# Moving one weight split and one PSUM copy into the MLA head loop, and transposing x one token tile at a time

### What is the reference?

```python
# start of the first block: norm of x, then the projections
hn = rms_norm(h, attn_norm[layer])
q, k, v = jnp.split(hn @ moba_w_qkv[layer], 3, axis=-1)
...
# hybrid mixer: causal attention over 8 heads, q and k of 96, v of 128
s = (jnp.einsum('bqhd,bkhd->bhqk', qn, k_nope)
     + jnp.einsum('bqhr,bkr->bhqk', qr, k_rope)).astype(jnp.float32) * scale
s = jnp.where(mask[None, None], s, -jnp.inf)
p = jax.nn.softmax(s, axis=-1).astype(v.dtype)
return jnp.einsum('bhqk,bkhv->bqhv', p, v)
...
yg = (y.reshape(b, S, D_SSD) * jax.nn.silu(z))      # z: 1024 columns of the input projection
y_ssd = rmsnorm(yg, ssd_norm_w)
return jnp.concatenate([y_ssd, y_mla], axis=-1) @ w_out
```

### What was edited?

In the MLA head loop ScalarE now splits unit `U_OUT + 1` after the exponentials of head 1, and VectorE splits it after the maximum of head 1; before, both did it after the loop, with `U_OUT + 2`. VectorE's copy of the second half of z moves from behind the maximum of head 2 to behind that split, so ahead of the maximum of head 2. At the start, the transposes of x go one token tile after the other, each behind its own load, where before they waited for both loads and went pair by pair. The helper `transposes` was there already.

```diff
@@ scalar: mla_heads
                 for h in range(HM):
                     head_exp(h0 + h, h, lambda b: bank(b, SEG), scale)
+                    if h == 1:
+                        splits(U_OUT + 1)
                     if h:
                         p_copy(h0 + h - 1, h - 1)
@@ vector: mla_heads
                     head_max(h0 + h, h, bank(h % 2, SEG), scale)
-                    if h == 2:
+                    if h == 1:
+                        splits(U_OUT + 1)
                         dve.wait_ge(z_half, 1)
                         V.tensor_copy(z[:, :, 512:D], ps[:, 4:6]).then_inc(z_raw, 1)
                     if h == 3:
@@ tensor: start
-            for t in range(TT):
-                pe.wait_ge(x_landed[t], 16)
-            for c in range(CT):
-                for t in range(TT):
-                    ins = T.transpose(ps[:, TBANK[c // 2], (c % 2) * S + t * P:(c % 2) * S + (t + 1) * P],
-                                      x[:, t, c * P:(c + 1) * P], ident[:])
-                if c % 2:
-                    ins.then_inc(tr_done, 1)
+            transposes(x, [(x_landed[t], 16) for t in range(TT)])
             for _ in range(10):
                 T.transpose(ps[:, 3, 0:P], x[:, 1, 0:P], ident[:])
```

### What does the profiler show before the change?

One profiled execution on the slowest core, in us unless ns is written; L12 is line 12 of the kernel. 1 busy time (PEld: TensorE's weight loads), 2 busy tenths in 40 slices (PEclk: granted clock), 3 DMA queues, 4 the chain that ended last, 5 costly groups with the idle time before them and its releaser, 6 DMA issues.

```text
span 1230.8 us, 19962 instructions
## 1 busy us (share of the span) xinstructions
PE 1198.2 (97%) x7963; PEld 1089.2 (88%) x7963; DVE 828.5 (67%) x1113; ACT 598.0 (49%) x789; POOL 71.1 (6%) x106
## 2 busy tenths in 40 slices
PE   8999999999999999999998999999999999999997
PEld 7897899999888889999988999997988888999996
DVE  6676778877767769777665755447886876554545
ACT  5545543444544555344456343436756755444433
POOL 9100011110000001111000000000000000000000
PEclk9999999999999999999999999999999999999999
DMA  7633598888363258888644555554551053555560
GB/s 248 221 128 109 213 338 306 304 270 291 126 206 105 101 196 313 295 301 277 223 137 153 190 189 174 183 172 151 173 201 69 11 205 127 185 193 176 176 211 35
DMA packets 143241, 236.38 MB, mean 192 GB/s; under 512 B 6358, under 2 KB 106951, under 8 KB 143175
## 3 DMA queue, kind: packets, MB, share of 16 engines
q1 hardware_dynamic: 130402, 196.73, 47.3%
q0 software_dynamic: 10400, 37.77, 8.7%
q10 hardware_dynamic: 2372, 0.96, 0.3%
HBM read 234.37 MB, written 1.05 MB: 191 GB/s over the span
## 4 chain that ended last, share of the span: by engine, by line
PE 91%; DVE 4%; ACT 3%; issue 1%; DMA 0%; SPq 0%; ACTq 0%; DVEq 0%
PE ps L1779 14%; PE ps L1781 13%; PE ps L1780 13%; PE ps L1854 10%; PE ps L1856 10%; PE ps L1858 10%; PE ps L1791 2%; PE ps L1793 2%; PE ps L1792 2%; PE ps L1943 1%; PE ps L2040 1%; PE ps L1945 1%; PE ps L1944 1%; PE ps L2025 1%; PE ps L1818 1%
## 5 line engine op out<-in xcount | busy, mean ns | idle before, releaser
L1037 DVE TENSOR_TENSOR wlo<-raw,whi 128x2048 fp32r<-128x2048 f32 (+2 forms) x187 | 421.5, 2259 | 184.3 <-ACT whi L593 183.8
L593 ACT ACTIVATE whi<-raw 128x2048 fp32r<-128x2048 f32 (+2 forms) x187 | 352.5, 1888 | 244.4 <-PE ps L1858 142.6
L1779 PE MATMUL ps<-ah,whi 128*128 128x256 f32 x1392 | 396.1, 285 | 8.8 <-DVE al L1100 3.8
L1780 PE MATMUL ps<-al,whi 128*128 128x256 f32 x1392 | 394.5, 283 | 0.0
L1781 PE MATMUL ps<-ah,wlo 128*128 128x256 f32 x1392 | 394.5, 283 | 0.0
L1779 PEld LDWEIGHTS ps<-ah,whi 128*128 128x128 f32 x1392 | 267.4, 192 | 13.3 <-issue 6.9
L1780 PEld LDWEIGHTS ps<-al,whi 128*128 128x128 f32 x1392 | 267.5, 192 | 1.8
L1781 PEld LDWEIGHTS ps<-ah,wlo 128*128 128x128 f32 x1392 | 267.4, 192 | 0.0
L1854 PE MATMUL ps<-whi,hh 128*128 128x512 f32 x376 | 117.2, 393 | 0.0
L1856 PE MATMUL ps<-wlo,hh 128*128 128x512 f32 x376 | 116.2, 390 | 0.0
L1858 PE MATMUL ps<-whi,hl 128*128 128x512 f32 x376 | 115.9, 389 | 0.0
(11 more groups left out here) (394 smaller groups left out, 1660.2 us busy)
## 6 DMA issues: line engine op xcount, KB each, us to landing
stage<-in_w_ada_dram POOLq DMA_DIRECT2D x72, 512.0 KB, 7.0
raw<-in_w_up_dram SPq DMA_DIRECT2D x32, 1024.0 KB, 7.4
raw<-in_w_down_dram SPq DMA_DIRECT2D x32, 1024.0 KB, 7.8
raw<-in_ffn_w_gate_dram SPq DMA_DIRECT2D x22, 1024.0 KB, 5.2
raw<-in_ffn_w_up_dram SPq DMA_DIRECT2D x22, 1024.0 KB, 5.2
raw<-in_ffn_w_down_dram SPq DMA_DIRECT2D x22, 1024.0 KB, 4.9
raw<-in_moba_w_qkv_dram SPq DMA_DIRECT2D x11, 1024.0 KB, 7.0
raw<-in_w_in_dram SPq DMA_DIRECT2D x10, 1024.0 KB, 5.0
```

The costliest lines, as they stand in the source:

```text
L593: A.activation(whi[:, s, 0:size], raw[:, s, 0:size], ACT.Copy).then_inc(w_hi, 1)
L1037: V.tensor_tensor(wlo[:, s, 0:size], raw[:, s, 0:size], whi[:, s, 0:size].bitcast(F32), ALU.subtract).then_inc(w_lo, 1)
L1779: T.matmul(o, wmh, xh[:, c], start=(c == 0), stop=False)
L1780: T.matmul(o, wmh, xl[:, c], start=False, stop=False)
```

### How fast was the old version?

| | before |
|---|---|
| median of 3 runs | 1232.47 us (1232.44 to 1233.43) |
| the profiled execution's own time, and its span | 1232.47 us, 1230.8 us |
| busy: PE, DVE, ACT | 97%, 67%, 49% of the span |
| chain that ended last: PE, DVE, ACT | 91%, 4%, 3% |
| split of a unit, mean of 187: ACT `whi` L593, DVE `wlo` L1037 | 1888 ns, 2259 ns |
| loads of x: two of 512 KB, issue to landing, median | 4.5 us |
| granted PE clock | 0.996 of full speed |

### What was expected?

The prediction took TensorE, busy 15.32 of 16 us in the head loop, to leave no slack for the delay: 1232.47 + 3.3 (head loop) - 0.2 (start) = 1235.6 us. It predicted 1235.5 us, range 1234.0 to 1236.4.

### Faster or slower?

The edit cost 0.58% of the run time.

| | before | changed |
|---|---|---|
| median | 1232.84 us (20 runs) | 1237.04 us (20 runs) |
| lowest to highest | 1232.13 to 1233.72 us | 1234.17 to 1247.51 us |
| profiled execution, its time and span | 1232.47, 1230.8 us | 1238.66, 1237.0 us |
| granted PE clock of the profiled execution | 0.996 | 0.993 |

The ratio is 1.0058, 95% interval 1.0037 to 1.0079. It is a ratio of means: the record has 37 executions of the changed kernel, the 20 of the table among them, with a mean of 1239.92 us. In the median the changed kernel is slower by 4.2 us. The spread is as much of the result as the median. The kernel before stays within 1.6 us; the changed one goes over 13 us, with 6 of its 20 executions above 1245 us. Its execution at 1234.17 us had a mean granted clock of 0.998, those at 1247 us one of 0.984. (The granted clock is the share of full speed at which TensorE was allowed to run.)

A forecast was written before the change was run, and what follows sets the result against it.

The forecast's parts named there:

- The delay of the head loop: MLA heads: the maximum of head 2 starts 3.3 us later, TensorE has nothing else to run, later heads cannot catch up.
- The wait priced only by its length: MLA heads, TensorE waiting for head 2: cost 3.3 us, all on the path, with no term for the clock.
- No spread foreseen: Whole kernel: 1235.5 us forecast, range 1234.0 to 1236.4, with part of the delay perhaps won back.
- The start: Transposes of x at kernel start: ten end at about 7.4 us against 7.58, only the first pair counts, 0.1 to 0.2 us saved.
- What was taken away: One whi and one wlo split near 978 us: the 2.29 us of VectorE are off the path, gain 0.
- The rival: Head loop hides the wait; the removed 2.29 us of VectorE held up the output projection: 1230.0 us; chance of faster 0.02.

### Why was the prediction wrong?

The prediction was 1235.5 us, range 1234.0 to 1236.4; the measured median is 1237.04 us. The direction was right and the size too small.

**Main cause of the outcome.** In the loop over the attention heads, VectorE now does a weight split (2.29 us, after 2.81 us of idle while ScalarE makes the first half) and a copy (1.22 us) before the row maximum of head 2. TensorE has nothing else next in its program and waits 3.23 us. That moves all that follows by 3.1 us. The granted clock of TensorE then is 0.50 for 6.8 us, which costs 2.8 us more in the profiled execution. With only a delay of about the same length put before that maximum and no split moved, the kernel took 1237.28 us against 1231.98. With the change in the head loop alone it took 1237.18 us against 1232.11. With that change and TensorE kept busy in the wait, by 26 transposes whose result nobody reads, it took 1234.87 us against 1232.11. So about 3 us are the wait, and about 2 us of the median are the clock.

**The delay of the head loop: right.** The prediction said that the maximum of head 2 would start 3.3 us later, that TensorE has no slack behind it and that no head would catch up. Measured: the transposes of head 2 come 3.13 us later relative to those of head 0. With the clock held up, the heads from 2 to 7 took 8.99 us against 9.07 before, so next to nothing was won back.

**The wait priced only by its length: wrong, the step that failed.** The sum counted 3.3 us for the wait and nothing for what it does to TensorE's clock, which measured 2.8 us in the profiled execution and 2.3 us between the medians with the wait left idle and filled. The trace before had the warning: ahead of the last SwiGLU it shows a wait of 1.74 us that ends at 1032.9 us and, from 1034.0 to 1037.4 us, 3.4 us at half the clock with TensorE busy. The 40 digits of the profile's page, 31 us each, read 9 throughout; slices of 1 us behind each longer wait show it. The Trainium skill, page "TensorE: Matmul & The Clock Gate", section "Part 1: The HAM clock gate", says that a hardware block sets the array's clock by how busy the array has lately been, 2.4 GHz when busy and 1.2 GHz when idle. The fall behind the long wait agrees with it: the granted clock was 1.00 until 2.7 us of the 3.23 us had passed, 0.50 for the next 6.8 us, and then 1.00 again with TensorE busy. In the same section the page calls the slow stretch at a kernel's start variable between runs of one kernel. In the traces of this case a fall in mid-kernel varies too: the same wait of 1.74 us was followed by one in the kernel before and by none in the changed one.

**No spread foreseen: wrong.** The range of 1234.0 to 1236.4 us took the change for a fixed delay. The 20 executions of the changed kernel run from 1234.17 to 1247.51 us. On record are 37 of it, and those above 1243 us have a mean granted clock of 0.984 to 0.989, the fastest 0.998. The fastest are as short as those with TensorE kept busy in the wait (from 1234.30 us), so in some executions the idle wait seems to cost no clock; none of those was profiled. A profiled execution of 1245.61 us, of the kernel with the head loop change alone, shows a second fall of about 20.5 us in the SSD stage, worth 8.0 us. What brings the clock down there is open. TensorE was busy for 21.90 of the 23 us before, its last waits were 0.34, 0.17 and 0.17 us, and the kernel before has nearly the same waits at full clock. The rule of the Trainium skill above does not fit this fall: TensorE was busy for 20.00 of 20 us in it, at 0.50. The same page, section "A second HAM failure mode: psum-queue depth-cycling", tells of another kernel, in bf16, whose clock goes up and down from short idle times between groups of matmuls; this stage has short idle times, yet no run here removed them. With a long wait left idle, 17 of 55 executions were above 1240 us (three kernels together); with TensorE kept busy in it, 2 of 22. So they seem rarer but do not end, and the first fall is not their only condition.

**The start: a gain of 0.1 to 0.2 us was forecast, too little for these runs to show.** Over 11 executions with the start change alone the ratio is 0.9999 (0.9991 to 1.0008), an interval of about 1 us to each side. The prediction let the first tile of x land at 5.0 us and ten transposes end at 7.4. In the profiled execution of the changed kernel it landed at 5.44 and the ten took 2.41 us, to 7.90, later than the 7.58 of the kernel before. With the start change alone it landed at 5.31 and they took 1.80 us, to 7.15, with the same granted clock of 1.00. Why they were faster there is open.

**What was taken away is worth nothing: right.** The prediction gave no gain to the split that no longer stands after the loop, as TensorE was busy there all the time. The changed kernel is 6.84 us behind at head 7 and 6.82 us at the transposes of the SSD output, 46 us later. The rival, 1230.0 us by a shorter output projection, fails by this.

### What carries over to other kernels?

Before work is moved into an engine's idle time, look at who waits for the next thing on that engine: here 3 us idle on VectorE stood ahead of a step that TensorE needed at once, and the other half of the work came too late to fit in. A new wait of TensorE can cost its length and, behind it, part of the time at half clock (3.1 and 2.8 us here). Look at the granted clock in slices of 1 us behind the waits that are there already, and give a wider range upward. Where such a wait can't be avoided, work for TensorE in it that changes no result may help: here it gave back about 2 us of the median and put ten of eleven executions within 1.5 us, but it gave back nothing of the wait itself, which the kernel before did not have.

### What did the runs show of the hardware?

With waits of 3.23 and 3.36 us the granted clock fell to 0.50 for about 6.8 us in all three profiled executions, beginning 2.2 to 2.7 us into the wait. Behind a wait of 2.10 us it fell for about 3.4 us. Waits of 1.74 and 1.80 us were followed by a fall of about 3.4 us in some of the eight profiled executions and by none in the others. With the wait filled by 26 transposes (3.00 us in all) the clock stayed at 1.00. At the lower clock a head of this loop took 3.47 us instead of 1.86. In one execution the clock also fell with TensorE busy the whole time and stayed at 0.50 for 20.5 us, 24 us after it had come back to 1.00.
